# First convolution tap on ScalarE, and a pair's attention steps ahead of its convolutions on VectorE

## The diff under test

ScalarE writes the first of the five taps (a copy with a scale per partition) as soon as the group is ready, and VectorE adds the other four. On VectorE, the convolutions of the groups of a pair's place 0, so far ahead of the next pair's band mask, now stand behind that pair's divisions, together with those of place 1; the copy of the attention rows (`pair_rows_dve`) moves between the maxima and the divisions. On ScalarE the work for the first group, with the rounding of the weights of the second k unit, moves ahead of pair 0's copies.

```diff
+        def conv_act(act, j):
+            to, src, weight = conv_tap(j, 0)
+            act.wait_ge(p_ready, j + 1)
+            nc.scalar.activation(to, src, ACT.Copy, scale=weight).then_inc(first_tap, 1)
+
         def conv_dve(dve, j):
...
             dve.wait_ge(p_ready, j + 1)
...
-            for i in range(CONV_W):
...
-                if i == 0:
-                    op = nc.vector.tensor_scalar_mul(to[:, lo:hi], src, weight)
-                else:
-                    op = nc.vector.scalar_tensor_tensor(to[:, lo:hi], src, weight, to[:, lo:hi],
-                                                        op0=ALU.mult, op1=ALU.add)
+            dve.wait_ge(first_tap, TAPS_BEFORE + CONVS.index(j) + 1)
+            for i in range(1, CONV_W):
+                to, src, weight = conv_tap(j, i)
+                op = nc.vector.scalar_tensor_tensor(to, src, weight, to, op0=ALU.mult, op1=ALU.add)
...
@@ group_act
             if j in PREPARED_AT:
                 proj_high(act, PREPARED_AT[j])
+            if kind in ("k", "q"):
+                conv_act(act, j)
...
@@ mixed_act
             sink_act(act, 3)
+            group_act(act, PRE)
             for p in range(ATT_Q // 2):
...
                 keep_second_act(act, p)
-                if p == 0:
-                    group_act(act, PRE)
...
@@ mixed_dve
             for p in range(ATT_Q // 2):
                 last = p == ATT_Q // 2 - 1
-                for j in groups_done(p, (0,)):
-                    group_dve(dve, j)
-                if p + 1 < ATT_Q // 2:
+                if not last:
                     band_dve(dve, p + 1)
                     maximum_dve(dve, 2 * p + 2)
                     maximum_dve(dve, 2 * p + 3)
+                    pair_rows_dve(dve, p)
                     scale_probabilities_dve(dve, 2 * p + 2)
                     scale_probabilities_dve(dve, 2 * p + 3)
-                if not last:
-                    pair_rows_dve(dve, p)
-                for j in groups_done(p, (1,)):
+                for j in groups_done(p, (0, 1)):
                     group_dve(dve, j)
                 if last:
                     pair_rows_dve(dve, p)
```

More of the change, by code:

```diff
@@ L2124, in rope_dve, with conv_tap @@
                 nc.vector.tensor_tensor(o[:, :, :, 1], a[:, :, :, 1], b[:, :, :, 1], ALU.add).then_inc(roped, 1)
-        def conv_dve(dve, j):
[L2128 to L2132, removed]
+        def conv_tap(j, i):
+            kind, u, which, at, size = GROUPS[j]
+            first, end = (0, N_LAT) if at < N_LAT else (N_LAT, N_ALL)
+            shift = 2 - i
+            lo, hi = max(at + shift, first), min(at + size + shift, end)
+            col = which + (4 if kind == "k" else 0)
+            return ((kT if kind == "k" else qT)[:, which, lo:hi], psum[:, bank_of(j), lo - shift - at:hi - shift - at],
+                    more[:, 16 + 8 * i + col:17 + 8 * i + col])
+        first_tap, TAPS_BEFORE = rope_kept, len(ROPED)
+        CONVS = [j for j, o in enumerate(GROUPS) if o[0] in ("k", "q")]
+        def conv_act(act, j):
+            to, src, weight = conv_tap(j, 0)
+            act.wait_ge(p_ready, j + 1)
+            nc.scalar.activation(to, src, ACT.Copy, scale=weight).then_inc(first_tap, 1)
+        def conv_dve(dve, j):
             dve.wait_ge(p_ready, j + 1)
-            if kind == "q" and j == first_of(9):
+            if j == first_of(9):
                 nc.vector.memset(qT[:, :, 0:2], 0.0).then_inc(conv_step, 1)
```

## The program it belongs to

```python
def _centred_dwconv(x, w, b):
    T = x.shape[1]
    pad = CONV_W // 2                       # CONV_W = 5
    xp = jnp.pad(x, ((0, 0), (pad, pad), (0, 0)))
    out = xp[:, 0:T] * w[0]
    for j in range(1, CONV_W):
        out = out + xp[:, j:j + T] * w[j]
    return out + b
...
    p_l = h_lat @ w_in
    p_c = h_ctx @ w_in
...
    qk = jax.nn.silu(_centred_dwconv(p[..., OFF_QM:OFF_VM], conv_w, conv_b))
...
    s_loc = jnp.einsum('bjikgd,bjrkd->bjkgir', qb, kb).astype(F32) * scale
    s_ctx = jnp.einsum('bjikgd,bckd->bjkgic', qb, kc).astype(F32) * scale
    s_loc = jnp.where(valid[None, :, None, None], s_loc, -jnp.inf)
    m = jnp.maximum(jnp.maximum(s_loc.max(-1), s_ctx.max(-1)), sink_f)
    e_loc = jnp.exp(s_loc - m[..., None])
    e_ctx = jnp.exp(s_ctx - m[..., None])
    den = e_loc.sum(-1) + e_ctx.sum(-1) + jnp.exp(sink_f - m)
```

## Baseline

| what | before |
|---|---|
| time, median of 3 | 2141.25 us |
| profiled execution, its own time and its span | 2147.81 us, 2146.0 us |
| busy: PE, VectorE, ScalarE, POOL | 2115.7, 1528.2, 893.1, 188.1 us |
| chain that ended last, by engine | PE 89%, DVE 4%, DMA 3%, ACT 2% |
| PE waits for the convolution of k (L2147), 1000 to 1310 us | 3.2 us, once |
| PE waits for the silu of q (L2994), same stretch | 0.7 us, once |
| granted PE clock, 1036 to 1060, 1060 to 1084, 1084 to 1108, 1108 to 1132 us | 0.93, 1.00, 1.00, 0.86 |
| PE busy in these stretches of 24 us | 20.18, 23.84, 22.39, 20.77 us |
| first tap, 128x512 (L2145) | 0.75 us each |

### Its profile

How to read it: one execution, slowest core, us unless ns; L and a number is a source line. 1 busy time by engine, 2 the same in 40 slices (tenths; PEclk the granted TensorE clock), 3 DMA queues, 4 the chain that set the end, 5 groups by cost and what they waited for, 6 DMA issues and landing times.

```text
span 2146.0 us, 31690 instructions
## 1 busy us (share of the span) xinstructions
PE 2115.7 (99%) x11542; PEld 1787.6 (83%) x11542; DVE 1528.2 (71%) x2576; ACT 893.1 (42%) x1569; POOL 188.1 (9%) x212
## 2 busy tenths in 40 slices
PE   8999999999999999999999999999999999999998
PEld 4888888888888888899778878888888888888886
DVE  5678888777648877765673476756867767667787
ACT  4522222222237446542454437733533233336445
POOL 0000000000000001090110104611000000000001
PEclk8999999999999999999999999999999999999999
DMA  8044544555459565733230004342243434349773
GB/s 295 28 126 145 155 142 133 157 162 162 128 190 348 192 209 157 210 104 94 91 109 21 22 19 121 101 133 89 84 133 113 141 117 156 122 132 335 260 234 112
DMA packets 261841, 310.38 MB, mean 145 GB/s; under 512 B 19350, under 2 KB 164686, under 8 KB 261710
## 3 DMA queue, kind: packets, MB, share of 16 engines
q1 hardware_dynamic: 261422, 308.52, 44.7%
q10 hardware_dynamic: 288, 0.13, 0.0%
HBM read 242.13 MB, written 66.45 MB: 144 GB/s over the span
## 4 chain that ended last, share of the span: by engine, by line
PE 89%; DVE 4%; DMA 3%; ACT 2%; issue 1%; SPq 1%; POOL 1%; DVEq 0%; POOLq 0%
PE psum L1327 11%; PE psum L1328 11%; PE psum L1329 11%; PE psum L1529 7%; PE psum L1527 7%; PE psum L1528 7%; PE psum L2056 3%; PE psum L2058 3%; PE psum L2057 3%; PE psum L875 2%; PE psum L876 2%; PE psum L877 2%; PE psum L1347 2%; PE psum L1346 2%; PE psum L1345 2%; PE psum L3150 1%
## 5 line engine op out<-in xcount | busy, mean ns | idle before, releaser
L1327 PE MATMUL psum<-x_mix_h,x_op_h 128*128 128x512 f32 x640 | 251.0, 392 | 1.0 <-DVE v_sum L1135 1.0
L1328 PE MATMUL psum<-x_mix_l,x_op_h 128*128 128x512 f32 x640 | 249.5, 390 | 0.0
L1329 PE MATMUL psum<-x_mix_h,x_op_l 128*128 128x512 f32 x640 | 249.3, 390 | 0.0
L1527 PE MATMUL psum<-s_high 128*128 128x512 f32 x616 | 239.7, 389 | 0.0
L1529 PE MATMUL psum<-s_high,s_low 128*128 128x512 f32 x616 | 239.6, 389 | 0.0
L1528 PE MATMUL psum<-s_low,s_high 128*128 128x512 f32 x616 | 239.6, 389 | 0.0
L1514 DVE TENSOR_TENSOR s_low<-s_raw,s_high 128x1024 fp32r<-128x1024 f32 x154 | 187.3, 1220 | 51.7 <-ACT s_high L1475 51.7
L1475 ACT ACTIVATE s_high<-s_raw 128x1024 fp32r<-128x1024 f32 x154 | 161.2, 1057 | 123.6 <-PE psum L1529 56.1
L1019 ACT ACTIVATE x_op_h<-raw 128x512 fp32r<-128x512 f32 x140 | 86.2, 628 | 204.1 <-PE psum L1329 121.0
L1019 ACT ACTIVATE x_op_h<-w_sum 128x512 fp32r<-128x512 f32 x160 | 97.0, 625 | 163.2 <-DVE w_sum L997 108.4
L1329 PEld LDWEIGHTS psum<-x_mix_h,x_op_l 128*128 128x128 f32 x640 | 120.1, 188 | 25.5
(11 more groups left out here) (427 smaller groups left out, 5108.1 us busy)
## 6 DMA issues: line engine op xcount, KB each, us to landing
raw<-in_ffn_w SPq DMA_DIRECT2D x88, 512.0 KB, 5.4
f_terms<-g_half SPq DMA_DIRECT2D x154, 256.0 KB, 2.3
s_raw<-f_terms SPq DMA_DIRECT2D x154, 256.0 KB, 3.2
s_raw<-in_ffn_w SPq DMA_DIRECT2D x154, 256.0 KB, 4.1
ada_slice<-in_w_ada SPq DMA_DIRECT2D x112, 256.0 KB, 3.1
c_raw<-in_ffn_w SPq DMA_DIRECT2D x22, 512.0 KB, 3.6
p_raw<-in_w_in SPq DMA_DIRECT2D x22, 512.0 KB, 4.0
early<-in_w_ada SPq DMA_DIRECT2D x16, 512.0 KB, 6.5
```

Of the source, the lines that this page charges most:

```text
L1327: nc.tensor.matmul(o, wh[:, k], high(k), start=i < 4 and k == 0, stop=False, skip_group_check=i > 3)
L1328: nc.tensor.matmul(o, wh[:, k], low(k), start=False, stop=False, skip_group_check=i > 3)
L1329: last = nc.tensor.matmul(o, wl[:, k], high(k), start=False, stop=k == KH - 1, skip_group_check=i > 3)
L1527: nc.tensor.matmul(o, h[:, 0, rows], h[:, 1], start=i == 0 and q in (0, 1, 6), stop=False, skip_group_check=True)
```

## Measured

About level: a run takes 0.33% more time than it did.

The changed kernel takes 2148.24 us (median of 20 runs, 2146.12 to 2154.95) against 2141.63 us for the kernel before (20 runs, 2137.11 to 2146.58): a ratio of 1.0033, 95% interval 1.0027 to 1.0040. It is slower, by about 7 us.

What follows compares the result with a forecast made beforehand. PE was taken to bound the stage, so only its idle times and clock count. Terms of 4.6 + 2.1 - 1.8 - 0.8 + 1.5 = 5.6 us, plus about 2 us for low clock, gave 2148.5 us, range 2143 to 2153.5.

Steps and rivals of the forecast that it cites:

- The first wait: Before the short 256-wide group in k head 1: bank free about 1081.9 us, wanted at 1077.25 us; PE stands about 4.6 us.
- The second: In the next unit, k head 2: bank free at 1102.7 us, wanted at 1099.0 us; PE stands 3.7 us.
- the idle time of 1.6 us: Shortly after the bank is wanted in the next unit: PE's idle time today, some 1.6 us, replaced by the 3.7 us stand.
- the wait of 3.8 us for pair 1's divisions: Weight rounding moved ahead on ScalarE starts GpSimd's part sooner and removes PE's 3.8 us wait for pair 1's divisions.
- a price of about 2 us: Before pair 0's second transposes: the earlier weight rounding on ScalarE costs about 2 us.
- The one long wait for a convolution: PE's one wait for a convolution in the old kernel, 3.2 us, shrinks by one tap, 0.8 us.
- the wait for the silu of q: At the stage's end: two taps stand ahead of the silu of q, 1.5 us more.
- The sum of waits: Over the stage: 4.6 + 2.1 - 1.8 - 0.8 + 1.5 = 5.6 us more.
- low clock behind the new stops: PE's stretches at the lower clock behind the new stops: about 2 us more, estimated from 0.93 and 0.86 around old stops.
- twenty first taps: On VectorE: twenty first taps of 0.75 us each leave an engine that PE seldom waits for.
- The way to no loss: Earlier VectorE maxima and ScalarE copies remove both waits and low clock, banks free in time: 2136 us; faster 0.06.

## Review

### Why the prediction was right

The kernel was forecast at 2148.5 us (2143 to 2153.5), slower with a chance of 0.70; it took 2148.24 us against 2141.63.

The main cause is the bank. Two 512-wide groups of k, in heads 1 and 2 (counted from 0), are followed by a short group of 256 columns, so PE asks for their PSUM bank again soon. Before, VectorE convolved them ahead of the next pair's band mask; afterwards behind that pair's divisions. PE then stood 4.60 and 3.66 us waiting for those convolutions, and behind both waits its matmuls ran for some us at 1.2 GHz. With just these two convolutions put ahead of the mask again and all else of the change left in, the kernel took 2139.70 us, a ratio to before of 0.9997 (0.9988 to 1.0006) instead of 1.0033; its stage was 9.2 us shorter, 5.2 us of it waits and 4.0 us matmuls at the higher clock.

Point by point, with what was forecast and what the traces showed:

- The first wait: 4.6 us forecast, 4.60 measured. The second: 3.7 forecast, 3.66 measured, and the idle time of 1.6 us that PE had there before was gone, as forecast (PE in the kernel before: `1105.59 0.65 PE L2511 MATMUL psum<-ident,att_p 128*128 128x128 f32 x4 [1.61 <-ACT near_pT L2519]`). Both were read off the old trace: scores' end, plus 4.05 us to the last division, plus 3.1 us for four taps, against the moment at which PE had begun on that bank.
- Rounding the second k unit's weights earlier on ScalarE was to start GpSimd sooner and so take away the wait of 3.8 us for pair 1's divisions, for a price of about 2 us, a figure for which the forecast showed no row. The wait went, and the price was 1.06 us. With this move alone undone, the 3.8 us came back, ScalarE waited 4.58 us for GpSimd instead of 2.29, and the stage grew by 3.1 us.
- The one long wait for a convolution that was there before went from 3.2 to 2.5 us; 0.8 less was forecast.
- At the end of the stage the two taps on ScalarE lengthened the wait for the silu of q from 0.7 to 1.8 us; 1.5 more was forecast.
- Not foreseen: a wait of 1.13 us in head 2, where a tap on ScalarE stood behind 2 us of weight rounding, and one of 0.33 us for a convolution of q.
- The sum of waits was forecast at 5.6 us more and measured at 5.6 (16.3 against 10.7 us). That it is so exact is luck: the misses cancel, 0.9 us too much for the price of the rounding and 0.4 us at the silu against 1.5 us of waits that were not foreseen.
- For low clock behind the new stops about 2 us were forecast, and PE's busy time in the stage grew by 1.9 us. This is luck in part, too. The two new waits alone cost 4.0 us in slower matmuls, as the kernel with two convolutions put back shows. Some 2 us came back elsewhere, where old stops went or shrank: the granted clock rose from 0.93 to 1.00 from 1036 to 1060 us and from 0.86 to 0.93 from 1108 to 1132 us. The forecast did not count that.
- The forecast took twenty first taps at 0.75 us each off VectorE. Sixteen take that; the four of 256 columns took 0.47 us. Its sum does not use the figure.
- The way to no loss that it named was that earlier maxima and copies take away both old waits while the banks come free in time. The old waits went (3.8 and 1.6 us), but the banks did not come free in time.

What the forecast said of the first taps, that taking them off VectorE would bring little because PE seldom waits for VectorE, held: with all five taps back on VectorE and the new order kept, the kernel took 2152.47 us, so the taps' move is not what cost the time. Whether it gains anything under the new order stays open, since the intervals of the two ratios overlap (1.0038 to 1.0064 and 1.0027 to 1.0040). Their price shows elsewhere: with the two convolutions put back ahead of the mask, the tap of the first waited in ScalarE's program behind a copy of transposes, and VectorE idled 3.10 us for it. With all convolutions of that place put ahead of the mask again, PE's waits for the divisions came to 5.7 us, and the time to 2141.94 us, a ratio of 1.0009 (1.0000 to 1.0017). Nor did the plain copy with a scale between the exponentials cost a table load: there are eight of them, 1283 ns each, before and after. The Trainium skill, page "ScalarE: Activation LUTs", section "Table sets: the hidden batching unit", says that cheap functions such as copy are in every set, and the trace agrees.

### What to carry to other kernels

When work is reordered on an engine that is not the bottleneck (VectorE was busy for 71% of the span), ask for each piece which buffer it frees and when the bound engine wants that buffer next. Here a deadline that two convolutions missed, by 4.60 and 3.66 us, outweighed up to 0.75 us of VectorE's time saved on each of twenty. Uneven groups set such deadlines: in this kernel the alternating banks ran out at the short group behind a long one. Count the clock with the wait: the two stops cost PE 8.3 us of waiting and 4.0 us of slower matmuls behind them. And a step that is handed to another engine starts when that engine's program reaches it, not when its input is ready: the tap began 1061.53 - 1059.29 = 2.2 us after PE had left the group.

### What the runs showed of the hardware

The granted clock of the first 60 us differs from execution to execution, and the lower it is, the later all that follows. With two convolutions put back it was 1.00 and the stage began at 1028.25 us; with the convolutions of place 0 put back, 0.97 and 1030.03 us; with the taps put back, 0.94 and 1032.70 us; with the rounding put back, 0.91 and 1033.87 us; with the change whole, 0.97 and 1029.58 us; before the change 1.00 in the first 30 us and 0.77 in the next, and 1036.24 us. The matmuls ahead of the stage are the same in all of them. So two single spans, which here differ by 0.3 us, can hide a change of 7 us, and a stage has to be measured from a point of its own.

Short waits do not always bring the lower clock: behind the wait of 2.50 us for a convolution, near 1118 us with the convolutions of place 0 put back and near 1115 us with two of them, the clock from 1108 to 1132 us was 1.00 in the first trace and 0.93 in the second, where it was 0.65 from 1116 to 1120 us, right behind the wait.
